# A hybrid decoder trunk on one core: attention output in another order of tiles, and a ninth slot for expert tiles in layer 1

### Which function is being tuned?

```python
def reference(x, mem, ...):
    for l in range(DEPTH):                      # DEPTH = 2
        mix = even_mixer(...) if l % 2 == 0 else odd_mixer(...)
        x = layer_norm(ALPHA * x + mix, ln_g[l, 0], ln_b[l, 0])
        xa = memory_cross_attn(x, mem, wq_x[l], wk_x[l], wv_x[l], wo_x[l])   # ends in o @ wo
        x = layer_norm(ALPHA * x + xa, ln_g[l, 1], ln_b[l, 1])
        ff = hierarchical_moe(x, ...)           # top 1 of 4 groups, top 2 of 8 experts in it
        x = layer_norm(ALPHA * x + ff, ln_g[l, 2], ln_b[l, 2])
    return x

def expert_block(args):                         # w1, w3: [1024, 512] each expert, w2: [512, 1024]
    xblk, e = args
    hid = jax.nn.silu(xblk @ w1[e]) * (xblk @ w3[e])
    return hid @ w2[e]
```

### What does the change do?

The eight products are taken in the order (0,0) (1,0) (0,1) (1,1) (2,0) (3,0) (2,1) (3,1), so that column 0 of all rows is done after six, and rows 2 and 3 are completed by the last two. The transposes and logits of rows 0 and 1 keep their place behind the sixth product. VectorE does `route_first` ahead of row 2, not ahead of row 3. The sum of residual and product is written to `xs` itself and normalised there, not in `work`.

In layer 1 the eighth expert tile (number 7, counted from 0) goes to a ninth slot of two pieces of 8 KB per partition: the first 2048 columns of `area_e`, and `gb`, which holds the gains and offsets of the norms. It is used for this one tile. Its load waits until all rows are normalised; tiles behind it take the slots in the old round, so each stands one slot earlier in it. The gains and offsets of the third norm of layer 1 are loaded behind the gather of pair 5.

```diff
-AREA_X, AREA_KV = RING, RING + 1
+AREA_X, AREA_KV, PIECES = RING, RING + 1, RING + 2
+PIECES_LAYER, PIECES_TURN = 1, 7
+PIECE = 2048
 SLOT_ORDER = ((0, 4, 5, 2, 3, AREA_X, 1), (1, 0, AREA_KV, 4, 5, 2, 3, AREA_X))
...
-WO_ORDER = ((0, 0), (1, 0), (0, 1), (1, 1), (2, 0), (2, 1), (3, 0), (3, 1))
-ROUTE_FIRST, ROUTE_AT = (0, 1), (3, 0)
+WO_ORDER = ((0, 0), (1, 0), (0, 1), (1, 1), (2, 0), (3, 0), (2, 1), (3, 1))
+ROUTE_FIRST, ROUTE_AT = (0, 1), (2, 1)
...
         if kind == "moe":
             l, p, j = name[1:]
-            slot = SLOT_ORDER[l][turns[l] % len(SLOT_ORDER[l])]
+            order, n = SLOT_ORDER[l], turns[l]
             turns[l] += 1
+            if l == PIECES_LAYER and n == PIECES_TURN:
+                slot = PIECES
+            else:
+                slot = order[(n - (l == PIECES_LAYER and n > PIECES_TURN)) % len(order)]
             free = release[slot]
...
+            if slot == PIECES:
+                return area_e[:, 0:PIECE], gb[:, :, :].rearrange("p a b -> p (a b)")
...
+                if isinstance(place_, tuple):
+                    for n, piece in enumerate(place_):
+                        sp.dma_start(piece, rows_of[:, n * PIECE:(n + 1) * PIECE]).then_inc(signal, 16)
...
-                    row = work[:, t % 2, :]
+                    row = xs[:, t, :] if what == "wo" else work[:, t % 2, :]
...
-                           between=lambda t: route_first(l) if t == 3 else None)
+                           between=lambda t: route_first(l) if t == 2 else None)
...
-                load_gb(3 * l + 2)
+                if l != PIECES_LAYER:
+                    load_gb(3 * l + 2)
...
+                    if l == PIECES_LAYER and p == GB_PAIR:
+                        main[l].wait_filled(pool, "H", PIECES_TURN // PAIR_TILES, 0)
+                        load_gb(3 * l + 2)
```

More of the change, by code:

```diff
@@ L60 @@
 O_BEFORE = {6: (0, 1), 7: (2, 3)}
-WO_ORDER = ((0, 0), (1, 0), (0, 1), (1, 1), (2, 0), (2, 1), (3, 0), (3, 1))
-ROUTE_FIRST, ROUTE_AT = (0, 1), (3, 0)
+WO_ORDER = ((0, 0), (1, 0), (0, 1), (1, 1), (2, 0), (3, 0), (2, 1), (3, 1))
+ROUTE_FIRST, ROUTE_AT = (0, 1), (2, 1)
 LOOP_TILES = {3: "k", 8: "v"}
 LOOP_TILE = {"k": 1, "v": 0}
-V_SLOT, ROUTER_PAIR = 2, 5
+V_SLOT, ROUTER_PAIR, GB_PAIR = 2, 5, 5
 HALVED = (0, PAIRS - 1)
@@ L93, in proj_rows @@
                     job("route", l, r)
+                turn[0] += 2
             if what == "mix" and l == 0 and (t, c) == MEMT_AT:
@@ L205, in schedule @@
         area_free(AREA_X, "route", l, TT - 1)
+        if l == PIECES_LAYER:
+            stream.append(("rows", PIECES, TT * (3 * l + 2)))
         quarter = lambda n: job("k", 1, 0, n) if l == 0 else None
@@ L232, in place_tiles @@
 def place_tiles(stream):
-    landed, release = [0] * (RING + 2), [None] * (RING + 2)
+    landed, release = [0] * (RING + 3), [None] * (RING + 3)
     tile_slots, splits = {}, {}
@@ L243, in place_tiles @@
             continue
+        if kind == "rows":
+            release[name] = ("rows", last)
+            continue
         if kind == "moe":
             l, p, j = name[1:]
-            slot = SLOT_ORDER[l][turns[l] % len(SLOT_ORDER[l])]
+            order, n = SLOT_ORDER[l], turns[l]
             turns[l] += 1
+            if l == PIECES_LAYER and n == PIECES_TURN:
+                slot = PIECES
+            else:
+                slot = order[(n - (l == PIECES_LAYER and n > PIECES_TURN)) % len(order)]
             free = release[slot]
-            landed[slot] += 32 if p in HALVED else 16
+            landed[slot] += 32 if p in HALVED or slot == PIECES else 16
             if p in HALVED and j % 2 == 0:
@@ L513, in trunk @@
         x_dram = [nc.dram_tensor(f"x_rows{l}", [S, D], F32, kind="Internal").ap() for l in range(DEPTH)]
-        landed = [sem(f"slot_landed{n}") for n in range(RING + 2)]
+        landed = [sem(f"slot_landed{n}") for n in range(RING + 3)]
         mid_filled = sem("mid_filled")
@@ L598, in moe_view, with part_of @@
                 return area_kv[:, :]
+            if slot == PIECES:
+                return area_e[:, 0:PIECE], gb[:, :, :].rearrange("p a b -> p (a b)")
             return ring[:, slot, :]
+        def part_of(place_, at_, n):
+            if isinstance(place_, tuple):
+                return place_[at_ // PIECE][:, at_ % PIECE:at_ % PIECE + n]
+            return place_[:, at_:at_ + n]
         def tile_view(slot, k):
@@ L640, in wait_free @@
                     wait_filled(sp, *free[1])
+                elif free and free[0] == "rows":
+                    sp.wait_ge(x_ready, free[1])
                 elif free and free[0] == "mid":
@@ L648, in load_moe @@
                 w, e, k = ((w1, a, 8), (w3, a, 8), (w1, b, 8), (w3, b, 8), (w2, a, 4), (w2, b, 4))[j]
-                sp.dma_start(place_, w[l, bass.ds(e, 1)].rearrange("o (p k) n -> p (o k n)", k=k)).then_inc(signal, 16)
+                rows_of = w[l, bass.ds(e, 1)].rearrange("o (p k) n -> p (o k n)", k=k)
+                if isinstance(place_, tuple):
+                    for n, piece in enumerate(place_):
+                        sp.dma_start(piece, rows_of[:, n * PIECE:(n + 1) * PIECE]).then_inc(signal, 16)
+                else:
+                    sp.dma_start(place_, rows_of).then_inc(signal, 16)
             def load_halves(l, place_, j, a, b, signal):
@@ L661, in _ @@
             for n, (kind, name, _) in enumerate(stream):
-                if kind == "area":
+                if kind in ("area", "rows"):
                     continue
@@ L1053, in hidden @@
                         mm = pe.matmul(dst[half * SLOTS:(half + 1) * SLOTS, :], xgt[:, k, b * SLOTS:(b + 1) * SLOTS],
-                                       w[half][:, k * HID:(k + 1) * HID], start=(k == 0), stop=(k == KD - 1))
+                                       part_of(w[half], k * HID, HID), start=(k == 0), stop=(k == KD - 1))
                 mm.then_inc(*at_.fills("H", p, b))
```

### Where does the old version spend its time?

One profiled execution on the slowest core, in us unless ns is written; L12 is line 12 of the kernel. 1 busy time (PEld: TensorE's weight loads), 2 busy tenths in 40 slices (PEclk: granted clock), 3 DMA queues, 4 the chain that ended last, 5 costly groups with the idle time before them and its releaser, 6 DMA issues.

```text
span 1689.2 us, 18143 instructions
## 1 busy us (share of the span) xinstructions
PE 1578.8 (93%) x7464; PEld 936.1 (55%) x7464; DVE 702.2 (42%) x1151; ACT 340.3 (20%) x532; POOL 89.0 (5%) x119
## 2 busy tenths in 40 slices
PE   8999999999999999999989998999799998989994
PEld 6879877844534444343478877868344343334431
DVE  4756344733233223232645365247433332333336
ACT  4233441111111111111221213331111111111110
POOL 3000000101000000000000000001000000000000
PEclk9999999999999999999999999998799999999997
DMA  9225311799999999999642223035799999999992
GB/s 309 92 84 186 138 50 75 298 372 419 367 427 426 422 426 426 427 428 423 268 145 93 90 96 125 1 122 231 311 403 427 426 426 428 427 426 427 427 422 100
DMA packets 71220, 490.47 MB, mean 290 GB/s; under 512 B 7377, under 2 KB 7457, under 8 KB 43489
## 3 DMA queue, kind: packets, MB, share of 16 engines
q1 hardware_dynamic: 62704, 468.73, 67.9%
q0 software_dynamic: 8432, 20.55, 3.4%
HBM read 491.35 MB, written 6.29 MB: 295 GB/s over the span
## 4 chain that ended last, share of the span: by engine, by line
PE 74%; DMA 19%; DVE 4%; issue 1%; ACT 1%; SPq 1%; DVEq 0%; POOLq 0%
PE ps L738 30%; PE ps L1053 17%; DMA ring<-in_w_dram 12%; DMA area_x<-in_w_dram 7%; PE ps L1093 7%; PE ps L1043 3%; PE ps L1106 2%; PE ps L1107 2%; PE ps L1080 2%; PE ps L910 2%; PE ps L933 2%; PE ps L1022 1%; PE ps L780 1%; PE ps L842 1%; DVE xs L1495 1%
## 5 line engine op out<-in xcount | busy, mean ns | idle before, releaser
L1053 PE MATMUL ps<-ring,area_b 128*64 128x512 f32 x1424 | 402.1, 599 | 26.6 <-DMA ring<-in_w_dram 17.0
L1053 PEld LDWEIGHTS ps<-ring,area_b 128*64 128x64 f32 x1424 | 130.4, 138 | 222.7 <-issue 222.7
L1797 DVE TENSOR_TENSOR area_a<-area_a,ps 64x512 f32<-64x512 f32 x64 | 69.4, 1084 | 412.4 <-ACT area_a L1341 412.2
L1093 PE MATMUL ps<-ring,area_a 128*64 128x512 f32 x736 | 198.4, 595 | 0.0
L1475 DVE TENSOR_TENSOR w_lo<-ring,w_hi 128x2048 fp32r<-128x2048 f32 x50 | 112.4, 2288 | 123.8 <-ACT w_hi L1224 123.7
L1817 DVE TENSOR_TENSOR xs<-xs,ps 128x512 f32<-128x512 f32 x240 | 151.1, 683 | 26.1 <-PE ps L1107 24.4
L1341 ACT ACTIVATE area_a<-ps 64x512 f32<-64x512 f32 x64 | 37.9, 592 | 512.1 <-PE ps L1053 457.7
L1804 DVE SCALAR_TENSOR_TENSOR y_lo<-ps,gate_of,y_hi 128x512 fp32r<-128x512 f32 x64 | 48.0, 751 | 203.8 <-ACT y_hi L1350 203.8
L1053 PE MATMUL ps<-area_x,area_b 128*64 128x512 f32 x272 | 123.2, 607 | 4.1 <-DMA ring<-in_w_dram 4.1
L1224 ACT ACTIVATE w_hi<-ring 128x2048 fp32r<-128x2048 f32 x50 | 93.1, 1912 | 112.0 <-PE ps L738 105.8
L1093 PEld LDWEIGHTS ps<-ring,area_a 128*64 128x64 f32 x736 | 60.9, 137 | 95.9 <-issue 95.9
(11 more groups left out here) (232 smaller groups left out, 1871.1 us busy)
## 6 DMA issues: line engine op xcount, KB each, us to landing
ring<-in_w_dram SPq DMA_DIRECT2D x135, 2048.0 KB, 23.0
area_x<-in_w_dram SPq DMA_DIRECT2D x23, 2048.0 KB, 22.3
ring<-in_w_dram SPq DMA_DIRECT2D x38, 1024.0 KB, 17.7
area_kv<-in_w_dram SPq DMA_DIRECT2D x10, 2048.0 KB, 25.5
ring<-in_w_in_odd_dram SPq DMA_DIRECT2D x6, 2048.0 KB, 8.0
ring<-in_wk_x_dram SPq DMA_DIRECT2D x4, 2048.0 KB, 8.3
ring<-in_wv_x_dram SPq DMA_DIRECT2D x4, 2048.0 KB, 11.9
ring<-in_wq_x_dram SPq DMA_DIRECT2D x4, 2048.0 KB, 7.7
```

Of the source, the lines that this page charges most:

```text
L1053: mm = pe.matmul(dst[half * SLOTS:(half + 1) * SLOTS, :], xgt[:, k, b * SLOTS:(b + 1) * SLOTS], w[half][:, k * HID:(k + 1) * HID], start=( ...
L1093: mm = pe.matmul(dst[b * SLOTS:(b + 1) * SLOTS, :], hidt[b][:, q, :], w[b][:, q * D + h * HALF:q * D + (h + 1) * HALF], start=(q == 0), st ...
L1797: dve.tensor_tensor(hid[b].rearrange("s (q p) -> s p q", q=4), silu_sb.rearrange("s (p q) -> s p q", q=4), ps[SLOTS:P, H_BANKS[b], :].rear ...
```

### How fast was the old version?

| what | value |
|---|---|
| median time | 1689.29 us |
| the profiled execution's own time, its span | 1691.11 us, 1689.2 us |
| TensorE, VectorE, ScalarE busy | 93%, 42%, 20% |
| the chain that ended last: TensorE, DMA | 74%, 19% |
| last product of the attention output ends, layer 0, layer 1 | 312.71 us, 1169.47 us |
| transposes of row 3 start, layer 0, layer 1 | 319.85 us, 1174.70 us |
| first expert matmuls of layer 1 start | 1200.16 us |
| layer 1 tile loads issued: two tiles, one tile | 1246.46 us, 1257.43 us |
| gains and offsets of the third norm of layer 1: issue, size, time to landing | 1175.52 us, two of 512 KB, 15.2 and 20.5 us |

### What was expected?

TensorE waits for VectorE, then the gather; layer 1's experts are paced by TensorE, then by DMA from about 1257 us. 2.2 + 2.7 - 3.2 + 2.5 = +4.2, so 1693.5 us; range 1689 to 1697.5.

### Did it help?

The kernel needs nearly the same time, 0.25% more.

The changed kernel takes 1694.87 us, the median of 10 runs (1693.0 to 1699.58), against 1689.64 us before (10 runs); the ratio is 1.0025, with an interval of 1.0014 to 1.0036: slower by a quarter of one per cent, 2.4 to 6.1 us.

The account below looks back on a forecast made before the run.

Parts of the forecast that it names:

- Row 2 behind `route_first`, in layer 0: Layer 0, after the last output product: TensorE fills its waits with key products, so only row 2's lateness shows, about +2.2 us.
- Rows 2 and 3 late, in layer 1: Layer 1, VectorE after the last product: row 2 ends at about 1171.5 us, row 3 at 1177.3, +2.7 us.
- The first gather, shortened by earlier tile loads: Layer 1's first gather: weight slots free some 11 us earlier, queue nearly empty, 6.74 us down to about 3.5, -3.2 us.
- The ninth slot and the late load of gains: Layer 1's experts: the slot gains 0, and 1 MB of gains moved into the saturated stretch costs +2.5 us.
- the slot's lead of one tile: Layer 1's experts: one 2 MB tile, 4.9 us, loaded early, but the lead is spent before DMA becomes the limit: 0.
- the 1 MB of gains: Layer 1's saturated stretch: 1.05 MB at 427 GB/s, all on the path, +2.5 us.
- DMA for the limit from 1257 us on: Layer 1's experts: paced at first by TensorE, then by DMA from about 1257 us to the end, at 427 and 425 GB/s.

### Why the prediction held on the total, and which of its steps did not

The forecast was 1693.5 us, 4.2 above the kernel before; measured were 1694.87 us and a ratio of 1.0025 (1.0014 to 1.0036), which is 4.2 us. That the total is met is luck: two terms missed in opposite directions. Layer 0 cost more than was forecast, by the clock, which the forecast left out, and the ninth slot with the late load of gains cost less.

**The main cause is the new order of the output products in layer 0.** Row 2 is completed later there and stands behind the choice of experts for rows 0 and 1 (`route_first`) on VectorE, so TensorE waits for it, and its small matmuls behind that run at a lower clock. With the order changed in layer 0 alone the kernel took 1.0033 times the time of before (1.0021 to 1.0046), about 5.6 us; with the order in both layers, no ninth slot and the gains loaded early, 1.0033 again (1.0020 to 1.0047). Changed in layer 1 alone it took 0.9993 (0.9982 to 1.0005) in a second sample of 12 runs, after a first of 7 runs had said 1.0022 (1.0010 to 1.0035). The two samples contradict each other; the second is followed here because in both traces layer 1 takes no longer than before. Writing and normalising the sum in `xs` itself, alone, changed nothing (0.9998, 0.9985 to 1.0011).

- **Row 2 behind `route_first`, in layer 0.** Forecast: TensorE fills its other waits with the key products of layer 1, so only row 2's lateness shows, +2.2 us. As idle time this came true: TensorE waits 2.03 us for VectorE's row 2 ahead of its transposes, where it waited for nothing before. As the cost of layer 0 it was too small: the stretch from the last product to the first expert matmul grew by 3.9 us with the order alone in layer 0 (31.84 to 35.72 us). 2.0 of them are idle time and 1.9 are the same matmuls at a mean granted clock of 0.86 in place of 0.89; in the changed kernel's own trace it was 5.2 us at 0.82 (31.84 to 37.02 us). The forecast had every matmul at the length it had before. The Trainium skill, "TensorE: Matmul & The Clock Gate", section "What's actually happening", says that the clock is set between half and full by how busy the array has been. The traces agree so far: the 16 logit matmuls behind the wait took 3.60 us in place of 1.95, about the step from 2.4 to 1.2 GHz. But with a key product moved ahead of row 2's transposes, idle time fell back to 4.6 us (4.0 before) and the clock was still 0.81, with the slow matmuls now in row 3's transposes and logits. And with layer 0 in the old order the stretch was 31.7 to 31.8 us in six traces and 33.4 us at 0.85 in a seventh, so the clock varies there without the new order as well. So the 2.0 us of waiting are shown; the 1.9 to 3.2 us by the clock are measured in the traces, and what decides them is open. So is the remainder between the 3.9 us of the trace and the 5.6 of the runs, which is within the interval.

- **Rows 2 and 3 late, in layer 1.** Forecast: +2.7 us on VectorE. Measured: row 3 is done 7.6 us behind the last product in place of 5.2, +2.4 us. This held. The chain that ended last runs through VectorE there, from 1164.00 to 1182.60 us in the changed kernel, and TensorE waits for it; its clock was at 0.57 between the last product and the first expert matmul before and is at 0.56 now, so no second cost by the clock comes on top as it does in layer 0.

- **The first gather, shortened by earlier tile loads.** Forecast: 6.74 us down to about 3.5, -3.2 us. Measured: 4.14 us, -2.6. With the new order in layer 1 alone the gather took 4.17 us; with the tile loads of that kernel held back to the last product it took 11.39 us, and the kernel 1.0037 times the time of before (1.0024 to 1.0050). In the changed kernel the two terms nearly cancel: layer 1's way from first transposes to first expert matmul is 46.94 us, 47.09 before. The Trainium skill, "DMA: Bandwidth & Descriptors", section "Issuing engines are not separate DMA queues", says that transfers begun by GpSimd and by SyncE run on the same 16 DMA engines and interleave. The traces agree: the same gather took 3.97 to 11.39 us, by what other transfers were still under way.

- **The ninth slot and the late load of gains.** Forecast: the slot's lead of one tile, 4.9 us, is wholly spent before DMA becomes the limit, and the 1 MB of gains is paid in full: +2.5 us together. By the traces this step failed in its size. Slot and late load alone gave 1.0002 (0.9988 to 1.0016), near zero, though that interval still holds +2.5 us. The giving back is there: tiles from number 16 on are issued when they were, and DMA moved 359 and 419 GB/s in the second and third pair of the changed kernel in place of 405 and 428, an estimated 3.5 us of the 4.9; the other 1.4 us survived. The 1 MB does cost about 2.5 us in the saturated stretch: with it alone moved, the stretch from the first expert matmul of layer 1 to the last w2 products is 456.87 us, 454.34 before. By these two the sum is +1.1 us, and it agrees with the changed kernel's 453.75 us against the 452.70 us of the kernel with the order alone. Against the 454.34 us of the kernel before it does not, but that stretch was also 453.61 us with only the norm in place and 452.79 us with the order changed in layer 0 alone, so it differs by up to 1.6 us between traces in which layer 1 does the same work. The forecast also took DMA for the limit from 1257 us on. DMA is full from there, but TensorE is busy 107.99 of the 108.00 us to 1365 us and waits for tiles only behind that.

- **What the forecast did not see in the late load.** In its old place the 1 MB stood ahead of the first gather. With the load alone moved, the gather took 3.97 us in place of 6.74 and the experts began 2.7 us sooner, and the kernel measured 0.9979 (0.9967 to 0.9991). The trace accounts for 0.2 us of that gain from layer 1's first transposes on; part of the rest goes with a mean granted clock of 0.975 against 0.973, and its cause is not shown. In the changed kernel the earlier tile loads and the later load of gains work on the same 2.6 us; the order alone, with the gains loaded early, already had a gather of 4.29 us, so they do not add.

### What carries over to other kernels?

When a product's tiles are reordered to free weights sooner, look at which row tile now completes last and what the engine that drains it has queued ahead: here 7 us of expert choice stood in front of a row that TensorE needed at once, and the layer in which TensorE had other work lost more than the layer in which it was waiting for VectorE, at 0.57 of its clock, anyway. A buffer used once buys a lead, and part of it is given back where the slots behind it wait for the same releases as before, here an estimated 3.5 us of 4.9: check at which tile the slots are back in the old round, and whether DMA is saturated by then. Before a transfer is moved out of a stretch "with slack", ask what small, late transfer, such as a gather, waits behind it there.

### What did the runs show of the hardware that was not expected?

- The time of one kernel goes with the mean granted clock of TensorE over the execution. In the run of slot and late load alone, five executions with 0.974 to 0.976 took 1688.2 to 1690.0 us, and seven with 0.968 to 0.971 took 1691.4 to 1698.3. Two traces of kernels with the old order in layer 0 show it in one place: from layer 0's first expert matmul to its second pair it is 26.39 us at 1.00 in the kernel before, and 29.22 at 0.88 with the order changed in layer 1 alone. And layer 1's first pair took 30.33 us at 0.87 before, 27.46 at 0.96 with slot and late load alone.
- An interval from 7 runs can miss: one kernel measured 1.0022 (1.0010 to 1.0035) and later, in 12 runs, 0.9993 (0.9982 to 1.0005). The kernel before itself measured 1691.68 us in 30 runs and 1690.11 in 13, on one chip. Effects of 0.2% here need the trace beside them.
- The gather of layer 1's first pair took 3.97 us without the 1 MB of gains ahead of it, 4.17 us with the tile loads issued early, 6.74 us before, 8.54 us with the ninth slot's tile still in the queue, and 11.39 us with the tile loads held back to the last product.
